# Loads, stores and zeroing moved between the stages of a transformer layer, and sample attention in another order

## What was changed

- The gate weights `wab`, the mLSTM biases and `m0` are loaded in the token stage; the other mLSTM states in the RG-LRU stage; the compression weights of the prompt (`phi1v`, `phi2`) in the mLSTM stage, into the room of `xT`.
- The stores of the token rows and the window copy from HBM to HBM move from the token stage to the RG-LRU stage, behind the state loads. The wait for all stores moves from the end of the mLSTM stage to the start of the next one's SP program.
- The zeroing of `rows_dram` moves from the RG-LRU stage to prompt attention, from a tile of its own.
- In sample attention the load of `w1v` moves from SP's queue, behind 16 raw pages, to the start of ScalarE's. Turns of raw tiles come 4 at a time between the turns of keys, the `hide` steps are placed otherwise (20 instead of 6 after the last scores), VectorE selects blocks after its copies of raw tiles instead of before the item, and the exponentials of the window come at key group 4 instead of 1.

```diff
@@ token stage
+                sp.wait_ge(w_zero, 1)
+                for j, name in enumerate(("lru_wa", "lru_wx")):
+                    for k in range(4):
+                        o = 64 * (k % 2)
+                        sp.dma_start(wab[o:o + 64, j, k // 2, o:o + 64], I[name][0, k]).then_inc(w_here, 16)
+                sp.dma_start(mlb[:, 0:1], I["ml_i_bias"].rearrange("a h -> h a"),
+                             allow_slow_non_contiguous=True).then_inc(ml_in, 16)
...
-                store(sp, O["win_s"][0, :, 0:WIN - ST].rearrange("b t c g d -> b (t c g d)"),
-                      I["state_nsa_win"][0, :, ST:WIN].rearrange("b t c g d -> b (t c g d)"))
...
@@ RG-LRU stage
+                    sp.dma_start(n0[:, :], I["state_mlstm_n"][0].rearrange("b h d -> b (h d)")).then_inc(ml_in, 16)
+                    for h in range(MLH):
+                        sp.dma_start(Cn[0:HD, h, :, :], I["state_mlstm_C"][0, :, h].rearrange("b e d -> e b d"))\
+                            .then_inc(ml_in, 16)
...
+                    store(sp, O["win_s"][0, :, 0:WIN - ST].rearrange("b t c g d -> b (t c g d)"),
+                          I["state_nsa_win"][0, :, ST:WIN].rearrange("b t c g d -> b (t c g d)"))
                     sp.wait_ge(last_out, 2)
...
-                    for s in range(NSL):
-                        pool.dma_start(rows_dram[P * s:P * s + P, :], ring[:, RING - 1, :, :].rearrange("p k n -> p (k n)"))\
-                            .then_inc(zeroed, 16)
@@ mLSTM stage
                     load_phi1(sp, phi1k, 0, phi1_here)
+                    load_phi1(sp, phi1v, 1, phi1_here)
+                    sp.wait_ge(w2_zero, 1)
+                    load_phi2(sp, phi2, phi1_here)
...
-                    sp.wait_ge(out_dma, stores[0])
@@ prompt attention
+                    pool.memset(zrow[:, :], 0.0).then_inc(zero_ready, 1)
+                    pool.wait_ge(zero_ready, 1)
+                    for s in range(NSL):
+                        pool.dma_start(rows_dram[P * s:P * s + P, :], zrow[:, :]).then_inc(zeroed, 16)
+                    pool.wait_ge(zeroed, 16 * NSL)
@@ sample attention
             def with_step(n):
-                return (range(0), range(4, 8), range(8, 16))[n] if n <= 2 else ()
-
-            HIDDEN = {3: (0, 10), 4: (10, 20), 5: (20, 32), 6: (32, 42), 7: (42, 52)}
-            TAIL = 58
+                return range(4 * n, 4 * n + 4) if n <= 3 else ()
+
+            HIDDEN = {4: (0, 12), 6: (12, 28), 8: (28, 32)}
+            MID, TAIL = 32, 52
...
-                    load_phi_rows(sp, w1[1], 1, s_w1v)
...
-                            keys(b, n)
-                            if n == 2 and b:
-                                turn_out(b - 1)
                             if n == 5:
                                 scores(b, 0)
+                            keys(b, n)
+                            if n == 6 and b:
+                                turn_out(b - 1)
...
-                            hide_part(52, TAIL)
+                            hide_part(MID, TAIL)
...
-                        turn_raw(b + 2, ahead[2:4])
+                        turn_raw(b + 2, ahead[2:3])
                         if more:
                             keys(b + 1, 0)
+                        turn_raw(b + 2, ahead[3:4])
...
+                    load_phi_rows(act, w1[1], 1, s_w1v)
...
-                            if n == 1:
+                            if n == 4:
                                 act.wait_ge(m_ready, b * 2 + 1)
...
+                        if more:
+                            copy_z(dve.tensor_copy, dve, b + 1, range(AHEAD, CT), 1)
+                        select_top(0)
+                        select_top(1)
+                        select_mask()
                         window_out(b)
-                        for n in range(1, NKT):
...
+                        if b:
+                            merge(b - 1)
+                        mask_table()
+                        scores_out(b, 0)
+                        if b:
+                            place(b - 1)
                         scores_out(b, 1)
```

More of the change, by code:

```diff
@@ L577, in build, with s4 @@
                                memtok[:, q, P * j:P * j + 512].rearrange("p (k c) -> p k c", k=4)))
+        state = ctx.enter_context(ExitStack())
+        def s4(name, shape):
+            return state.enter_context(nc.sbuf_tensor(name, shape, F32))
+        wab = s4("wab", [P, 2, 2, P])
+        mlb, m0, n0 = s4("mlb", [MLH, 2]), s4("m0", [MLH, NB]), s4("n0", [NB, 256])
+        Cn = s4("Cn", [HD + 1, MLH, NB, HD])
+        Cp, mend = s4("Cp", [HD + 1, MLH, HD]), s4("mend", [MLH, 9])
+        w_zero, w_here, ml_in = sem("lru_zero"), sem("lru_w"), sem("ml_in")
         with nc.Block() as block:
@@ new lines, in _ @@
+                sp.dma_start(mlb[:, 0:1], I["ml_i_bias"].rearrange("a h -> h a"),
+                             allow_slow_non_contiguous=True).then_inc(ml_in, 16)
+                sp.dma_start(mlb[:, 1:2], I["ml_f_bias"].rearrange("a h -> h a"),
+                             allow_slow_non_contiguous=True).then_inc(ml_in, 16)
+                sp.dma_start(m0[:, :], I["state_mlstm_m"][0].rearrange("b h -> h b"),
+                             allow_slow_non_contiguous=True).then_inc(ml_in, 16)
+            @block.gpsimd
@@ L610, in _ @@
+            def _(pool):
+                pool.memset(wab[:, :, :, :], 0.0).then_inc(w_zero, 1)
             @block.tensor
@@ L658, in build @@
             xc = t3("xc", [P, 2, NT])
-            wab = t3("wab", [P, 2, 2, P])
             gr = t3("gr", [P, 2, NT])
@@ L666, in build @@
             cl = t3("cl", [P, 2, 27])
-            hlT = t3("hlT", [9, 2, P])
-            clT = t3("clT", [27, 2, P])
-            w_zero, w_here, chain, lru_mm = sem("lru_zero"), sem("lru_w"), sem("lru_chain"), sem("lru_mm")
+            hlT = x_flat[0:9, 19 * P:21 * P].rearrange("p (k c) -> p k c", k=2)
+            clT = x_flat[0:27, 21 * P:23 * P].rearrange("p (k c) -> p k c", k=2)
+            chain, lru_mm = sem("lru_chain"), sem("lru_mm")
             conv_done, gates_done, sp_done = sem("conv_done"), sem("gates_done"), sem("softplus_done")
@@ L677, in _ @@
                 def _(sp):
[L678 to L682, removed]
+                    sp.dma_start(n0[:, :], I["state_mlstm_n"][0].rearrange("b h d -> b (h d)")).then_inc(ml_in, 16)
+                    for h in range(MLH):
+                        sp.dma_start(Cn[0:HD, h, :, :], I["state_mlstm_C"][0, :, h].rearrange("b e d -> e b d"))\
+                            .then_inc(ml_in, 16)
+                        sp.dma_start(Cn[HD:HD + 1, h, :, :], I["state_mlstm_n"][0:1, :, h, :]).then_inc(ml_in, 16)
+                    for q in range(QT):
+                        rows = slice(P * q, P * q + P)
+                        store(sp, O["kv_p"][0, 0, rows].rearrange("t c g d -> t (c g d)"),
+                              tok[:, q, TOKKV:TOKKV + 4, :].rearrange("p c n -> p (c n)"))
+                        store(sp, O["win_p"][0, 0, rows].rearrange("t c g d -> t (c g d)"),
+                              tok[:, q, TOKKV + 4:TOKKV + 6, :].rearrange("p c n -> p (c n)"))
+                    store(sp, O["kv_s"][0].rearrange("b t c g d -> (b t) (c g d)"),
+                          toks[:, TOKKV:TOKKV + 4, :].rearrange("p c n -> p (c n)"))
+                    for b in range(NB):
+                        store(sp, O["win_s"][0, b, WIN - ST:WIN].rearrange("t c g d -> t (c g d)"),
+                              toks[ST * b:ST * b + ST, TOKKV + 4:TOKKV + 6, :].rearrange("p c n -> p (c n)"))
+                    for q in range(2):
+                        store(sp, O["mem_p"][0, 0, P * q:P * q + P].rearrange("t c h d -> t (c h d)"), memtok[:, q, :])
+                    store(sp, O["win_s"][0, :, 0:WIN - ST].rearrange("b t c g d -> b (t c g d)"),
+                          I["state_nsa_win"][0, :, ST:WIN].rearrange("b t c g d -> b (t c g d)"))
                     sp.wait_ge(last_out, 2)
@@ L827, in load_phi1, with load_phi2 @@
             sp.dma_start(dst[:, :, :], I["phi_w1"][0, kv].rearrange("(c p) h -> p c h", p=P)).then_inc(sem_, 16)
+        def load_phi2(sp, w2, sem_):
+            sp.dma_start(w2[:, 0, 0:HD], I["phi_w2"][0, 0]).then_inc(sem_, 16)
+            sp.dma_start(w2[:, 1, HD:P], I["phi_w2"][0, 0]).then_inc(sem_, 16)
+            sp.dma_start(w2[:, 2, 0:HD], I["phi_w2"][0, 1]).then_inc(sem_, 16)
         with ExitStack() as c4:
@@ L845, in build @@
             nq = t4("nq", [HD, MLH, TS])
-            n0 = t4("n0", [NB, 256])
             n0T = t4("n0T", [HD, MLH, NB])
-            Cn = t4("Cn", [HD + 1, MLH, NB, HD])
             C0T = t4("C0T", [HD, MLH, NB, HD])
-            Cp = t4("Cp", [HD + 1, MLH, HD])
-            dg = t4("dg", [P, QT, P])
+            dg = wab[:, :, :, :].rearrange("p j k n -> p (j k) n")
             idle = ring[:, :, :, :].rearrange("p u k c -> p (u k c)")
@@ L863, in build @@
             db = t4("db", [HD + 1, MLH, NB])
```

(54 more changed lines are left out.)

4 lines of the change are left out of this document (removed).

## What the kernel has to compute

```python
def nsa_sample(pt, p, slopes, kv_pool, l, page_table, win_buf):
    q, (k_cmp, v_cmp, k_slc, v_slc, k_win, v_win) = nsa_split(pt)
    ...
    raw = kv_pool[l, page_table, :, 0:2].reshape(B, past, 2, G, D)
    ...
    kc = compress(raw[:, :, :, 0], p, 0)
    vc = compress(raw[:, :, :, 1], p, 1)
    o_cmp, p_cmp = cmp_attend(q, kc, vc, qpos, slopes)
    idx, valid = select_blocks(p_cmp, qpos, total)
    ...
    o_slc = jax.vmap(sel_attend_item, in_axes=(0, 0, 0, 0, 0, None, None))(q, kb, vb, kpos, valid, qpos, slopes)
    ...
    o_win = band_attend(q[:, None], kw[:, None], vw[:, None], qpos[None], kpos_w, slopes)[:, 0]
    y = nsa_merge(pt, o_cmp, o_slc, o_win)
```

## Where the time went without the edit

| | |
|---|---|
| time, median of 3 runs | 1624.07 us (1621.19 to 1625.46) |
| the profiled execution | 1625.0 us, its span 1622.9 us |
| TensorE busy | 1268.0 us, 78% |
| VectorE busy | 628.8 us, 39% |
| ScalarE busy | 384.6 us, 24% |
| GpSimd busy | 238.4 us, 15% |
| moved by DMA | 219.81 MB, mean 135 GB/s |
| token layout | about 231 to 257 us |
| RG-LRU, mLSTM | about 257 to 299, 299 to 420 us |
| prompt compression, prompt attention | about 420 to 447, 447 to 595 us |
| sample attention | about 595 to 1020 us |

### One profiled run, no edit

How to read it: one execution, slowest core, us unless ns; L and a number is a source line. 1 busy time by engine, 2 the same in 40 slices (tenths; PEclk the granted TensorE clock), 3 DMA queues, 4 the chain that set the end, 5 groups by cost and what they waited for, 6 DMA issues and landing times. The chain is left out here.

```text
span 1622.9 us, 25147 instructions
## 1 busy us (share of the span) xinstructions
PE 1268.0 (78%) x8795; PEld 926.0 (57%) x8795; DVE 628.8 (39%) x1811; ACT 384.6 (24%) x855; POOL 238.4 (15%) x365
## 2 busy tenths in 40 slices
PE   5899981287569964888888885697967479999991
PEld 4799970133456644666667663496856335455440
DVE  3733253434256631244333332456525502121115
ACT  2000022411025530344333333200321311111112
POOL 1000003000010024034444300000000211111112
PEclk9899995566569977899999996688989879999996
DMA  6143448400320039477776755221427235665524
GB/s 167 40 90 81 120 135 334 134 1 0 95 53 1 1 71 205 131 202 208 198 192 183 190 144 172 67 63 41 157 78 262 105 133 230 248 233 204 193 84 171
DMA packets 180839, 219.81 MB, mean 135 GB/s; under 512 B 78200, under 2 KB 150888, under 8 KB 173640
## 3 DMA queue, kind: packets, MB, share of 16 engines
q1 hardware_dynamic: 155912, 156.60, 32.5%
q0 software_dynamic: 24832, 61.94, 12.3%
HBM read 219.30 MB, written 41.60 MB: 161 GB/s over the span
## 5 line engine op out<-in xcount | busy, mean ns | idle before, releaser
L2765 PE MATMUL bank<-wgu,memtok 128*128 128x512 f32 x384 | 171.0, 598 | 1.8 <-DVE memtok L2968 1.8
L2765 PEld LDWEIGHTS bank<-wgu,memtok 128*128 128x128 f32 x384 | 73.6, 192 | 94.6 <-issue 94.6
L1627 POOL DMA_DIRECT2D rawc<-in_cache_nsa_kv x128 | 75.3, 590 | 192.2 <-PE bank L1811 172.7
L260 PE MATMUL bank<-h_high,w_low 128*128 128x272 f32 x384 | 81.9, 295 | 7.9 <-DVE w_low L220 4.0
L2787 PE MATMUL bank<-wdn,yT 128*128 128x512 f32 x192 | 86.5, 593 | 1.5 <-DVE yT L2973 0.9
L1685 DVE COPY ZTs<-bank 128x512 f32<-128x512 f32 x64 | 44.0, 688 | 101.8 <-PE bank L1740 101.8
L1751 PE MATMUL bank<-ZTs,w1v 64*128 64x128 f32 x1024 | 67.8, 285 | 17.1 <-DMA w1v<-in_phi_w 17.1
L260 PE MATMUL bank<-h_high,w_high 128*128 128x272 f32 x384 | 80.9, 293 | 0.0
L260 PE MATMUL bank<-h_low,w_high 128*128 128x272 f32 x384 | 80.8, 293 | 0.0
L1751 PEld LDWEIGHTS bank<-ZTs,w1v 64*128 64x128 f32 x1024 | 62.1, 195 | 26.7 <-DMA w1v<-in_phi_w 17.3
L260 PE MATMUL bank<-n_high,w_low 128*128 128x272 f32 x256 | 56.6, 304 | 16.4 <-DVE n_low L370 9.8
(11 more groups left out here) (579 smaller groups left out, 2442.2 us busy)
## 6 DMA issues: line engine op xcount, KB each, us to landing
kv<-in_cache_nsa_kv SPq DMA_DIRECT2D x256, 128.0 KB, 3.2
wgu<-in_exp_w_gate SPq DMA_DIRECT2D x24, 1024.0 KB, 4.8
wgu<-in_exp_w_up SPq DMA_DIRECT2D x24, 1024.0 KB, 7.0
wdn<-in_exp_w_down SPq DMA_DIRECT2D x24, 1024.0 KB, 4.9
rawc<-in_cache_nsa_kv POOLq DMA_DIRECT2D x128, 128.0 KB, 2.9
ring<-in_cache_nsa_kv POOLq DMA_DIRECT2D x112, 128.0 KB, 5.8
rows_dram<-ring POOLq DMA_DIRECT2D x24, 512.0 KB, 13.3
ring<-in_w_in SPq DMA_DIRECT2D x44, 256.0 KB, 3.7
```

The costliest lines, as they stand in the source:

```text
L260: mm = pe.matmul(out, a, c[:, at:at + out.shape[1]], start=start and m == 0, stop=stop and m == 2)
L1627: return eng.dma_start(dst[64 * half:64 * half + 64, :, :, :].rearrange("p a c n -> p a (c n)"), cache[bass.ds(page, 1), :, :, kinds, :].r ...
L2765: mm = pe.matmul(gemm_big[n % 2][:, :].rearrange("p (m f) -> p m f", m=2), XT[:, n % 2, k, :], w[:, :, k, :], start=(k == 0), stop=(k == K ...
```

## Forecast, written ahead of the run

Bound by short chains at stage borders and, in sample attention, by TensorE. Terms 15 + 5 + 6 + 5.5 + 2 + 8 + 17.5 = 59 us, from 1624 to 1565 us; range 1548 to 1584 us.

## Measured

The kernel now needs 4.0% less time.

The kernel after takes 1557.51 us (median of 4 runs, 1555.84 to 1558.78), the kernel before 1622.77 us beside it (1621.19 to 1625.46). The ratio is 0.9596, with a 95% interval from 0.9577 to 0.9614: 65 us less. The forecast of 1565 us was 7.5 us too high, within its range.

The account below looks back on a forecast made before the run.

Parts of the forecast that it names:

- The token stage: After token copying the stage stays open for the store queue, ScalarE idle 15.36 us; 15 us to come off.
- Gate weights: In RG-LRU, loaded behind the zeroing, they hold TensorE to 271.39, the convolution being done at 266.45; 5 us off.
- compression weights: In prompt compression they hold TensorE 5.61 us; loading them sooner takes off 5.5 us.
- mLSTM: States hold VectorE and through it ScalarE, 6.10 us: 6 us off; 2 more for the store wait leaving the stage's end.
- w1v: In sample attention the first item waits 17.15 us for it; asked for some 12 us sooner, transfers full: 8 us off.
- The items: In sample attention, 2.5 us of the 5.8 us TensorE idles in each of seven items, 17.5 us off.
- three reasons given for it: Within items: key turns between raw turns, block selection behind VectorE's copies, more hidden products ahead of the exponentials; 17.5 us together.
- The way to a slower end: Sample attention: issuing w1v holds ScalarE's queue, raw copies stop, items lose some 8 us net each: 1632 us; slower 0.02.

## Looking back

### Why the prediction was right, and what it missed

It said that the kernel would gain 59 us in seven terms, from 1624 to 1565 us; 65 us came (1622.77 to 1557.51 us, ratio 0.9596, interval 0.9577 to 0.9614).

The number was luck in part. The token stage's term holds only because of a second move for which the forecast had no such reason, some 5 us are a clock that happened to be higher, and the terms' misses go both ways.

- **The main cause** is that DMA work which no stage needed at once no longer holds stages open. Between the two profiles the token, RG-LRU, mLSTM and compression stages lost 36 of the 66 us, and the largest of these is the token stage, 25.7 to 10.6 us. The second cause, 23.5 us, is the order inside the eight items of sample attention; alone it took the kernel to 0.9865 of its time (0.9827 to 0.9903).
- **The token stage** (15 us off, as the stage stays open for SP's queue) came true to 0.1 us, but the reason given was half of it. With only the 4 MB copy of the old window, from HBM to HBM, moved to the next stage, the token stage fell to 11.2 us and the kernel gained nothing (ratio 1.0021, 0.9998 to 1.0044): RG-LRU, in which GpSimd's zeroing lay, grew from 42.9 to 57.6 us, as the zeroing met the copy, which took about half of the DMA engines' time, and landed at 296.4 us. With everything moved but the zeroing, RG-LRU took 66.2 us instead of 37.2, and the profile was 24.9 us longer than that of the kernel after. Both times the next stage began 1.3 us after the last zeroing landed. The gain needs both moves, and the forecast put the zeroing's move at nothing beyond the gates. The zeroing's move by itself was not run.
- **Gate weights** (5 us) and **compression weights** (5.5 us): 5.8 and 4.8 us. The gates' product now starts on VectorE's last convolution; the compression products wait 0.85 us instead of 5.61.
- **mLSTM** (6 us for the states, 2 us for the store wait at the end): 10.4 us. ScalarE's `lf`, which had waited for the states, comes 6.1 us sooner as forecast, and the stage's end, from the last store's issue to the next stage, is 1.5 instead of 3.0 us. The other 2.8 us are clock, and luck: the stretch from `lf` to the first state store took 101.0 us at a granted clock of 0.64 before and 98.3 us at 0.66 after. In two further runs of the kernel after, changed in sample attention alone, it took 96.0 us at 0.68 and 104.2 us at 0.61.
- **w1v** (8 us of the 17.15 us wait): 6.1 us; with the load put back on SP's queue the stretch was 65.4 us again against 59.2. Not the sign but the size was off, though the reason had been named: raw pages and w1v share full transfers (share of the DMA engines 1.05 up to the first page, where it was 0.32), the first raw page came 5.7 us later, and the last raw tile was turned 41 us into the stage instead of 31 us. The request came 17 us sooner in its stage (at its start, instead of 17.3 us into it), not 12.
- **The items** were forecast at 2.5 us in each of seven, 17.5 us. An item at full clock went from 45.1 to 42.4 us, 2.7 us. That is 19 us in seven; about 2 us more is a clock that fell in fewer items, and 2 to 3 us in the first and the last item are not divided further. This is the mis-sized term: 23.5 us for 17.5. Of the three reasons given for it, one is needed for nearly all of it. With the hidden products back in their old places an item took 45.0 us, all of the gain; with VectorE's block selection back ahead of its copies 42.9 us, a fifth of it. The waits that the new places removed are 1.4 us for the exponentials and 0.7 us for the last scores' keys. The key turns between the raw turns only moved waits: the raw turns' fell from 2.4 to 0.7 us, and 2 us of new ones came (key turns for a copy, window scores, cached pages). TensorE's busy time fell by 0.7 us an item as well, and came back with the old places; why is open. Neither the new places nor the new turns were run alone.
- **The way to a slower end** named ScalarE's queue being held while it issues w1v. SP's second request for w1v had taken 13.95 us behind 16 raw pages; on ScalarE's empty queue the two requests took 2.5 us together, and the pages were late for TensorE, not for ScalarE.

The runs do not part the gate weights, the states and the compression weights from each other; their terms are read from the trace, each by a wait that is gone.

### What to carry to other kernels

Before a transfer is moved out of a stage, look at what ends that stage and the next one: the second bound may be a few us behind the first, and a move that clears one stage can be paid in full in the next, above all where a large copy meets transfers that the stage's end waits for. Independent matmuls are well placed right ahead of a wait for another engine that cannot be shortened: with 6 instead of 20 hidden steps before the exponentials the items lost their whole gain, with the selection put back only a fifth of it. Compare items of a loop at the same granted clock before a small gain is believed, as a fallen clock can cost an item as much as the whole change gives it (1.6 to 3.3 us in the kernel before, against 2.7).

### What the runs showed of the hardware

- A stage in which GpSimd issued DMAs ended only after they had landed, twice with 1.3 us between (landed 296.4 and 305.0 us, next stage 297.75 and 306.25), though GpSimd's last issue took 0.5 us at 254.5 and 253.9. SP's transfers were not waited for. Whether the chip or the end of the block asks for it, the runs do not tell. The Trainium skill, Perfetto Trace Analysis, section "DMA Instruction — SWDGE (GPSIMD)", says that the end shown for such a DMA is when its descriptors are made, not when its data is moved; the trace agrees, with 41.9 us between issue and landing where the row shows 0.5 us.
- Two queues under way together, SP's with the window copy and GpSimd's with the zeroing, shared by packet and not by bytes: 48 packets each in 15 us, 3.12 against 0.16 MB. The Trainium skill, DMA: Bandwidth & Descriptors, section "Queues, rings and completion order", says that an engine goes round its queues packet by packet; the trace agrees, with these counts.
- The window copy (8 rows of 508 KB from HBM to HBM) never held more than half of the engines: 0.45 and 0.48 beside the zeroing, and 0.50 in the kernel after, where from 260 to 272 us no other queue was moving anything. The same page, DMA: Bandwidth & Descriptors of the Trainium skill, section "Why a DMA increments its semaphore by 16 and not by 1", says that a transfer is spread over the largest number of engines, up to 16, that divides the slowest dimension of both sides, 8 of 16 here; the trace agrees with that share, but no run copied the window in another shape.
- TensorE's granted clock fell to 0.96, 0.93 or 0.92 in some items of equal work and not in others. TensorE was then busy 1.3 to 3.0 us longer than in items at 1.00 of the same run; in the kernel before the items took 1.6 and 3.3 us more. In the item of 48.44 us it went to the lower level (0.50) when TensorE had been busy 0.64 us of 3 us and came back after two stretches of 3 us in which TensorE was busy 2.8 us each.
